# The order in which eight transposed input tiles take the PSUM banks, at the start of a hybrid decoder layer

### Which function is being tuned?

```python
D_MODEL, SEQ, N_META = 1024, 512, 16
def rms_norm(x, w):
    xf = x.astype(jnp.float32)
    y = xf * lax.rsqrt(jnp.mean(xf * xf, axis=-1, keepdims=True) + NORM_EPS)
    return (y * w.astype(jnp.float32)).astype(x.dtype)
def hybrid_layer(h, ...):
    xn = rms_norm(h, norm1_w)
    proj = xn @ w_in        # split into qa, ka, va, qg, kg, vg, rg, gdown, gate_a, gate_g
    ...
    y_attn = swa_with_sinks(qa, ka, va, attn_sinks) @ w_attn_branch
    gk = jax.nn.log_sigmoid((gdown @ gla_gate_up + gla_gate_bias)) / GLA_GATE_NORM
    ...
    h = h + (merged @ w_out) * valid[None, :, None]
    xn2 = rms_norm(h, norm2_w).reshape(B * T, D)
    y_ffn = hier_moe(xn2, router_group, router_expert, expert_w_gate, expert_w_up, expert_w_down)
    return h + y_ffn.reshape(B, T, D) * valid[None, :, None]
```

### What does the change do?

The ring of family "x", from which the eight transposed tiles take their banks in the order block 0 half 0, block 0 half 1, block 1 half 0 and so on, is turned. The rings of the other families stay.

```diff
         banks = Banks(tiles, [sem(f"bank{i}_full") for i in range(8)], [sem(f"bank{i}_free") for i in range(8)],
-                      {"x": [2, 0, 1, 3, 4, 5, 6, 7], "unit": [0, 1, 2], "S": [3, 4], "T": [5, 6], "O": [7]})
+                      {"x": [3, 4, 5, 6, 7, 0, 1, 2], "unit": [0, 1, 2], "S": [3, 4], "T": [5, 6], "O": [7]})
```

### Where does the old version spend its time?

The page is one execution under the profiler, slowest core; times in us unless marked ns, Lnnn a source line. Parts: engine busy times, 40 slices in busy tenths (PEclk is TensorE's granted clock), DMA queues, the critical chain, the costliest instruction groups (busy, mean ns, idle before and its releaser), DMA issues.

```text
span 657.7 us, 10015 instructions
## 1 busy us (share of the span) xinstructions
PE 638.5 (97%) x3887; PEld 462.3 (70%) x3887; DVE 391.0 (59%) x721; ACT 213.8 (33%) x436; POOL 110.7 (17%) x168
## 2 busy tenths in 40 slices
PE   5999999999999999999989999998999999999998
PEld 4779999998877787878789995344555454635355
DVE  4747434778898888876765577424354453526135
ACT  6446132234434444423335575200101010111112
POOL 3300025899300000000000011101010101010001
DMA  7442224202322211111553077999999999999933
GB/s 249 151 128 67 65 65 129 65 1 65 105 89 65 65 65 64 65 65 64 193 205 147 33 298 288 420 413 413 419 410 420 409 420 410 419 412 413 415 127 128
DMA packets 49794, 138.78 MB, mean 211 GB/s; under 512 B 6202, under 2 KB 28235, under 8 KB 41556
## 3 DMA queue, kind: packets, MB, share of 16 engines
q1 hardware_dynamic: 47298, 134.44, 53.5%
q0 software_dynamic: 2304, 3.64, 1.5%
q10 hardware_dynamic: 146, 0.07, 0.0%
HBM read 138.69 MB, written 4.19 MB: 217 GB/s over the span
## 4 chain that ended last, share of the span: by engine, by line
PE 86%; DMA 6%; DVE 3%; ACT 2%; issue 2%; SPq 0%; ACTq 0%; DVEq 0%
PE bank L1023 16%; PE bank L632 13%; PE bank L633 12%; PE bank L634 12%; PE bank L1037 8%; PE bank L1110 6%; DMA w_pair<-in_expert_w_up 3%; DMA w_pair<-in_expert_w_down 2%; PE bank L1017 1%; PE bank L874 1%; PE bank L976 1%; PE bank L1048 1%; PE bank L907 1%; PE bank L714 1%; PE bank L942 1%
## 5 line engine op out<-in xcount | busy, mean ns | idle before, releaser
L1023 PE MATMUL bank<-w_pair,xgT 128*64 128x512 f32 x512 | 112.1, 594 | 1.8 <-DMA w_pair<-in_expert_w_up 1.8
L1023 PEld LDWEIGHTS bank<-w_pair,xgT 128*64 128x64 f32 x512 | 37.4, 137 | 70.2 <-issue 69.4
L1635 DVE TENSOR_TENSOR wlo<-wraw,whi 128x2048 fp32r<-128x2048 f32 (+1 forms) x25 | 56.5, 2258 | 19.9 <-ACT whi L1313 19.9
L632 PE MATMUL bank<-whi,xhi 128*128 128x256 f32 x224 | 64.5, 288 | 0.0
L634 PE MATMUL bank<-whi,xlo 128*128 128x256 f32 x224 | 63.0, 281 | 0.0
L633 PE MATMUL bank<-wlo,xhi 128*128 128x256 f32 x224 | 63.0, 281 | 0.0
L632 PE MATMUL bank<-xhi,whi 128*128 128x512 f32 x152 | 62.4, 411 | 0.0
L1037 PE MATMUL bank<-w_pair,hT 128*64 128x512 f32 x256 | 56.7, 594 | 3.9 <-DMA w_pair<-in_expert_w_down 2.8
L633 PE MATMUL bank<-xlo,whi 128*128 128x512 f32 x152 | 60.2, 396 | 0.0
L634 PE MATMUL bank<-xhi,wlo 128*128 128x512 f32 x152 | 59.8, 394 | 0.0
L1997 DVE SCALAR_TENSOR_TENSOR hg<-bank,pair_w,hs 128x256 f32<-128x256 f32 x16 | 7.7, 484 | 84.2 <-ACT hs L1542 84.2
(11 more groups left out here) (333 smaller groups left out, 1302.3 us busy)
## 6 DMA issues: line engine op xcount, KB each, us to landing
w_pair<-in_expert_w_gate SPq DMA_DIRECT2D x32, 1024.0 KB, 10.9
w_pair<-in_expert_w_up SPq DMA_DIRECT2D x32, 1024.0 KB, 13.0
w_pair<-in_expert_w_down SPq DMA_DIRECT2D x32, 1024.0 KB, 17.6
wraw<-in_w_in SPq DMA_DIRECT2D x17, 1024.0 KB, 5.5
wraw<-in_w_out SPq DMA_DIRECT2D x4, 1024.0 KB, 5.0
h<-in_x SPq DMA_DIRECT2D x4, 512.0 KB, 5.2
wraw<-in_w_gla_branch SPq DMA_DIRECT2D x2, 1024.0 KB, 5.2
wraw<-in_w_attn_branch SPq DMA_DIRECT2D x2, 1024.0 KB, 5.1
```

The costliest lines, as they stand in the source:

```text
L632: nc.tensor.matmul(ps, lhi(k), rhi(k), start=(k == 0), stop=False)
L1023: last = nc.tensor.matmul(tiles[GU_BANK[s]][j * SLOT:(j + 1) * SLOT, :].rearrange("p (f n) -> p f n", f=2), xgT[:, k, s * P + j * SLOT:s * ...
L1635: nc.vector.tensor_tensor(wl, raw, wh.bitcast(F32), ALU.subtract).then_inc(s_lo, 1)
```

### What were the times without the change?

| what | value |
|---|---|
| time, median of 3 runs | 659.67 us (659.51 to 659.94) |
| the profiled execution's own time | 659.51 us |
| its span | 657.7 us |
| TensorE matmul busy | 638.5 us (97%) |
| VectorE busy | 391.0 us (59%) |
| ScalarE busy | 213.8 us (33%) |
| chain that ended last, by engine | PE 86%, DMA 6%, DVE 3%, ACT 2%, issue 2% |

### What was predicted before the run?

TensorE was taken to bound the kernel, busy 97% of the span. The gate product's delay of 2.6 us, with no refund, was added to 659.67 us, giving 662.3 us, with a range of 661.4 to 663.2 us.

### Faster or slower?

The kernel now needs 0.64% more time.

The changed kernel takes 663.90 us (median of 6 runs, 663.23 to 665.02) against 659.63 us before (658.94 to 659.94). The ratio is 1.0064, with a 95% interval of 1.0054 to 1.0075: 4.3 us slower.

What follows compares the result with a forecast made beforehand.

Steps and rivals of the forecast that it cites:

- the wait: Gate product, first after the transposes: waits for VectorE's last xlo pass, begins at about 20.25 us, 2.6 us later.
- nothing absorbs the delay: Later expert-weight waits of 2.8 and 1.8 us: their loads move along with TensorE's earlier work, so no refund.
- So TensorE goes on without a further gap, 2.6 us late: After the gate product: the query product's bank and weights are ready, low passes' waits met, so only 2.6 us late.
- a short slow stretch: Products behind the longer gap: could run slower for a short while, adding about 1 us; not in the sum.

### Why was the prediction right in its direction and too small in its size?

**The main cause.** The first product after the transposes, eight matmuls, writes bank 2. The turned ring gives bank 2 to the last of eight transposed tiles, which VectorE finishes reading at 20.3 us, instead of the first. TensorE's first product therefore began at 20.43 us instead of 17.66 us, and the idle stretch before it grew from 0.83 to 3.92 us. After that stretch TensorE's clock was at half, 1.2 GHz instead of 2.4 GHz, until about 24 us, and the eight matmuls of the first product took 3.52 us instead of 2.02 us. 2.77 + 1.50 = 4.27 us; measured were 663.90 - 659.63 = 4.27 us. That the two agree to the last digit is luck, since the two profiled executions, from which the terms come, are 663.98 - 659.51 = 4.47 us apart.

**Right: the wait.** The prediction worked out from the ring that this first product would wait for VectorE's last pass, not for ScalarE's last copy, and put that at 2.6 us. The trace has 2.77 us. The rest is the 0.14 us between the end of the last pass and the first matmul, and a start of the passes 0.05 us later.

**Right: nothing absorbs the delay.** The prediction held that TensorE's later waits for expert weights give nothing back, because the loads go into buffers that TensorE's own earlier work frees and so move along with it. The waits summed to 4.6 us before and 4.7 us after, and a load of these weights that was issued at 406.50 us before was issued 4.39 us later in the changed kernel. The 4.31 us by which the chain was late at the transposes of the meta tokens, the step behind the first products (31.43 against 27.12 us), is there at the end too, where the span is 4.5 us longer.

**Wrong: "So TensorE goes on without a further gap, 2.6 us late".** There was no further gap, but the matmuls themselves became slower. The prediction named a short slow stretch as a case outside its sum, priced it at about 1 us without a row behind the price, and ended its range at 663.2 us. In its sum the term stood at nothing. It was the rule: all 16 recorded executions of the changed kernel (663.22 to 665.02 us) show a mean granted clock of 0.997 or 0.995, and the stretch cost 1.5 us in the profiled one. The two at 0.995 took 664.41 and 665.02 us, the fourteen at 0.997 took 663.22 to 664.50 us. The term left out of the sum was the clock, of the same order as the wait that was counted. 662.3 + 1.5 = 663.8 us would have been within 0.1 us of the result.

**What shows that it was the clock.** With 11 unread products put into the gap and everything else as in the changed kernel, the first product still began at 20.28 us, the clock stayed at 1.000 in all four runs, the eight matmuls took 2.04 us, and the kernel took 662.29 us. With the old ring kept and only the first product made to wait for the last tile, the kernel took 663.84 us with the same slow matmuls (3.35 us). So no price of the bank assignment itself shows, to within a few tenths of a microsecond (the losses are 4.6 and 4.3 us), and the wait can be had without the fall of the clock. With bank 2 given to the seventh tile the record has the clock falling near 19.6 us, while TensorE still stood idle, 0.3 us before the first product.

**What shows how the clock depends on the idle stretch.** With bank 2 at other places in the ring, or with the wait or the filling products added, the stretch took other lengths. The lengths are those of the one profiled execution of each kernel; in these six the transposes ended anywhere from 16.44 to 17.07 us, so other executions can have stretches some tenths of a microsecond longer or shorter:

| kernel | idle before the first product | runs with a clock below 1.000 | median time |
|---|---|---|---|
| before | 0.83 us | 0 of 13 | 659.25 us |
| the change, with 11 unread products in the gap | 0.77 and 0.34 us | 0 of 4 | 662.29 us |
| bank 2 for the fifth tile | 2.12 us | 2 of 10 | 660.62 us |
| bank 2 for the seventh tile | 2.81 us | 3 of 4 | 663.03 us |
| bank 2 for the last tile (the change) | 3.92 us | 16 of 16 | 663.90 us |
| old ring, first product made to wait for the last tile | 4.04 us | 4 of 4 | 663.84 us |

The change was timed beside other runs of before, which took 659.63 us; its median is that of six of its 16 executions. With bank 2 for the fifth tile a run without the fall took 660.08 to 660.83 us and one with it 661.80 or 662.61 us. Within one kernel, then, the fall is worth one to two microseconds.

The Trainium skill, in "TensorE: Matmul & The Clock Gate", section "Part 1: The HAM clock gate (the "warmup" mystery)", says of TensorE that "the default state is throttled, and activity releases the throttle", and that the moment at which the clock rises varies from run to run. The traces agree with the first: 0.51 of full clock in the 3 us behind the idle stretch, and 1.00 from 24 us on, after matmuls without a gap. The second fits the mean clocks of the changed kernel, 0.997 in fourteen executions and 0.995 in two, though only one of them has a trace.

### What carries over to other kernels?

When a wait ahead of TensorE gets longer, add two terms: the wait, and what the work behind it costs if the clock falls. Here an idle stretch of about 2 us brought the fall in a fifth of the runs and one of about 4 us in all of them, for one to two microseconds. In a ring of PSUM banks, give the bank that the next stage takes first to the tile that is read first. If such a wait can't be removed, unread products in the idle stretch held the clock here and won back 1.2 to 1.6 us of the 4.3 us.

### What did the runs show of the hardware that was not expected?

TensorE ran the same 32 transposes at different speeds in the two profiled executions. The view by line gives the shortest, median and longest of them; in the kernel before:

```profile
L714 PE MATMUL bank<-cst,xr x32: 272/417/477, 10.6 to 16.6; 128*128 128x128 f32 x32
```

and in the changed kernel:

```profile
L714 PE MATMUL bank<-cst,xr x32: 272/280/480, 10.6 to 16.2; 128*128 128x128 f32 x32
```

Both have fast ones near 272 ns and slow ones near 480 ns, but the median is 280 ns in the changed kernel and 417 ns in the kernel before. The order of the banks is not what makes the difference: with the old ring and the added wait the median is 354 ns, against 417 ns with the old ring alone. It may be a clock that rose earlier; the granted clock is given as 1.00 over the whole stretch in both, so the records don't settle it. It has a consequence of a few tenths of a microsecond. In the kernel before, the transposes ended at 16.83 us and the first product began at 17.66 us; in the kernel with the filled gap they ended at 16.44 us and the first product behind them, a filling one, began at 17.22 us. The two timelines, the kernel before first:

```profile
10.59 6.24 PE L714 MATMUL bank<-cst,xr 128*128 128x128 f32 x32 [4.13 <-DVE xr L1646]
...
10.57 5.87 PE L718 MATMUL bank<-cst,xr 128*128 128x128 f32 x32 [4.14 <-DVE xr L1650]
```

After the change VectorE's passes set the start, so that spread no longer moves it; it only changes how long TensorE stands idle ahead of it. This would fit the filled gap's loss of 662.29 - 659.25 = 3.0 us, where the two profiled starts of the gate give 20.28 - 17.66 = 2.6 us, but no run isolated it, and the profiled execution of that kernel (661.67 us, the fastest of four) lost only 2.2 us against that of the kernel before.
